# Order of the fill units, a latent reload in four transfers, and a held residual load in an eight-core encoder block

## The edit

The fill units run in the order v, gate a, gate b, u, q. The reload is cut in four transfers of 1 MB, tied to units 126, 131, 139 and 144; the first two wait for the last scores, the third also for threshold 6. The four transfers with the second half of the residual's columns wait for the fourth WO block. Input tiles 2 and 3 wait for the third and fourth quarter of the first weights in place of the second and third.

```diff
-    FILL_COLS = [C_Q + k * 512 ...] + [C_U ...] + [C_V ...] + [C_GA ...] + [C_GB ...]
+    FILL_COLS = [first + k * 512 for first in (C_V, C_GA, C_GB, C_U, C_Q) for k in range(4)]
...
             if 2 <= T < 4:
-                sp.wait_ge(d_wk[T - 1], 16)
+                sp.wait_ge(d_wk[T], 16)
...
+        reload_at = {NU_SC + 3: 2, NU_SC + 8: 3, NU_SC + 16: 0, NU_SC + 21: 1}
         for u in range(NU):
-            if u == NU_SC + 14:
-                sp.wait_ge(p_S, NI)
-                sp.wait_ge(v_M, 7)
-                sp.wait_ge(d_cs, 16)
-                sp.dma_start(out=cT, in_=c_d).then_inc(d_cs, 16)
+            if u in reload_at:
+                cc = reload_at[u]
+                if cc == 2:
+                    sp.wait_ge(p_S, NI)
+                    sp.wait_ge(d_cs, 16)
+                if cc == 0:
+                    sp.wait_ge(v_M, 7)
+                sp.dma_start(out=cT[:, cc, :], in_=c_d[:, cc, :]).then_inc(d_cs, 16)
             sp.wait_ge(a_fe, u + 1)
-            sp.dma_start(out=fill_dram(u), in_=(bounceb if u < 64 else bounce)[u % 4])...
+            sp.dma_start(out=fill_dram(u), in_=(bounce if u < 96 else bounceb)[u % 4])...
...
         sp.dma_start(out=g2, in_=g2bc_d).then_inc(d_g2, 16)
+        sp.wait_ge(d_WO[3], 16)
         for q in range(4):
             sp.dma_start(out=hT[:, 2 * q:2 * q + 2, 1024:2048], ...)
...
-                if 64 <= u < 96:      # TensorE: the v units
+                if u < 32:
...
-        pe.wait_ge(d_cs, 32)
+        pe.wait_ge(d_cs, 80)
```

More of the change, by code:

```diff
@@ L332, in build_program @@
     NU, NI = 160, items_before(8)
-    FILL_COLS = [C_Q + k * 512 for k in range(4)] + [C_U + k * 512 for k in range(4)] + [C_V + k * 512 for k in range(4)] + [C_GA + k * 512 for k in range(4)] + [C_GB + k * 512 for k in range(4)]
+    FILL_COLS = [first + k * 512 for first in (C_V, C_GA, C_GB, C_U, C_Q) for k in range(4)]
     NU_SC = 123
@@ L349, in fill_dram @@
         if p < 4:
-            return q_d[p * 4 + c, :, tsl]
-        if p < 8:
-            return u_d[(p - 4) * 4 + c, :, tsl]
+            return v_d[u % 8, :, p * 512:(p + 1) * 512]
         if p < 12:
-            return v_d[u % 8, :, (p - 8) * 512:(p - 7) * 512]
-        return g_d[(p - 12) * 4 + c, :, tsl]
+            return g_d[(p - 4) * 4 + c, :, tsl]
+        if p < 16:
+            return u_d[(p - 12) * 4 + c, :, tsl]
+        return q_d[(p - 16) * 4 + c, :, tsl]
     def out_place(k):
@@ L385, in sp_program @@
         sp.dma_start(out=admb, in_=admb_d).then_inc(d_c, 16)
+        reload_at = {NU_SC + 3: 2, NU_SC + 8: 3, NU_SC + 16: 0, NU_SC + 21: 1}
         for u in range(NU):
-            if u == NU_SC + 14:
-                sp.wait_ge(p_S, NI)
-                sp.wait_ge(v_M, 7)
-                sp.wait_ge(d_cs, 16)
-                sp.dma_start(out=cT, in_=c_d).then_inc(d_cs, 16)
+            if u in reload_at:
[6 more added lines that the diff above has]
+                sp.dma_start(out=cT[:, cc, :], in_=c_d[:, cc, :]).then_inc(d_cs, 16)
             sp.wait_ge(a_fe, u + 1)
-            sp.dma_start(out=fill_dram(u), in_=(bounceb if u < 64 else bounce)[u % 4]).then_inc(d_fe[u % 4], 16)
+            sp.dma_start(out=fill_dram(u), in_=(bounce if u < 96 else bounceb)[u % 4]).then_inc(d_fe[u % 4], 16)
         for s in range(4):
@@ L902, in evict_fill @@
                 if u < 32:
[L903 to L909, removed]
+                    c = u % 8 * 4 + u // 8
+                    if u >= 4:
+                        act.wait_ge(a_vq, u - 3)
                     act.activation(out=bounce[u % 4], in_=ps[6 + u % 2][:, :], func=AF.Gelu_apprx_tanh, accum_out=vsum[:, c:c + 1]).then_inc(a_fe, 1)
                     act.wait_ge(a_fe, u + 1)
-                    if u >= 65:
-                        act.wait_ge(a_vq, u - 64)
+                    if u >= 1:
+                        act.wait_ge(a_vq, u)
                     act.activation(out=sqv, in_=bounce[u % 4], func=AF.Square, accum_out=vsq[:, c:c + 1]).then_inc(a_vq, 1)
-                else:
-                    if u < 100:
-                        act.wait_ge(a_vq, u - 67)
-                    act.activation(out=bounce[u % 4], in_=ps[6 + u % 2][:, :], func=AF.Sigmoid).then_inc(a_fe, 1)
+                elif u < 96:
+                    if u < 36:
+                        act.wait_ge(a_vq, u - 3)
+                    act.activation(out=bounce[u % 4], in_=ps[6 + u % 2][:, :], func=AF.Sigmoid).then_inc(a_fe, 1)
+                elif u < 128:
+                    act.activation(out=bounceb[u % 4], in_=ps[6 + u % 2][:, :], func=AF.Gelu_apprx_tanh).then_inc(a_fe, 1)
+                else:
+                    act.copy(out=bounceb[u % 4], in_=ps[6 + u % 2][:, :]).then_inc(a_fe, 1)
                 evicted.up()
```

## The computation

```python
xn = rms_norm(h, norm1_g)
z_a, q, c_kv, q_idx, k_idx, w_idx, gates = split(xn @ w_in)
y_a = spatial_gating_unit(gelu(z_a), ...)          # z_a = u | v; u * (W_s layernorm(v) + b)
y_b = indexer_sparse_attention(q, rms_norm(c_kv), q_idx, k_idx, w_idx, w_uk, w_uv)  # top 256 keys
g_a, g_b = split(sigmoid(gates))
h = h + (g_a * (y_a @ w_oa) + g_b * (y_b @ w_ob)) @ w_out
hn = rms_norm(h, norm2_g)
h = h + (silu(hn @ w_ff_gate) * (hn @ w_ff_up)) @ w_ff_down
return rms_norm(h, final_g)
```

## Baseline

| | |
|---|---|
| median of 3 runs | 2896.47 us (2893.66 to 2896.97) |
| the profiled execution | 2903.78 us, span of its slowest core (7) 2902.7 us |
| spans of cores 0 to 7 | 2878.2, 2881.8, 2885.4, 2890.9, 2883.7, 2876.0, 2899.2, 2902.7 us |
| TensorE matmuls busy | 2764.1 us (95%), granted clock 0.989 on core 7 |
| VectorE, ScalarE busy | 1400.1 us (48%), 1162.5 us (40%) |
| fill units on TensorE | from 301.8 to 1059.0 us |
| load of one `w_in` panel, issue to landing | 22.7 us, median |
| load of one `w_out` block, issue to landing | 75.3 us, median of 4 |
| residual load of 1 MB between 1750 and 2000 us | 44.7 us, median of 6 |
| mean DMA share between 1855 and 1900 us | 0.99 |

### One profiled run, no edit

The page is one execution under the profiler, slowest core; times in us unless marked ns, Lnnn a source line. Parts: engine busy times, 40 slices in busy tenths (PEclk is TensorE's granted clock), DMA queues, the critical chain, the costliest instruction groups (busy, mean ns, idle before and its releaser), DMA issues.

```text
span 2902.7 us, 54383 instructions; the slowest of 8 cores (2876.0 to 2902.7 us)
## 1 busy us (share of the span) xinstructions
PE 2764.1 (95%) x18770; PEld 1436.3 (49%) x18770; DVE 1400.1 (48%) x2566; ACT 1162.5 (40%) x2081; POOL 167.3 (6%) x141
## 2 busy tenths in 40 slices
PE   4999999999999899999999999979999999999998
PEld 2554333333334348888888444434444444444443
DVE  3771587769595938888877332232012112101115
ACT  4771577778875137777788100022000000000002
POOL 1110000000000000000000000000000000000000
PEclk9999999999999999999999999989999999999999
DMA  8668244457656952323121999936747666473792
GB/s 210 186 156 143 50 71 77 80 96 110 97 99 123 194 145 46 75 46 75 31 75 13 175 151 172 174 59 73 86 67 80 79 81 84 59 87 54 84 113 116
DMA packets 297094, 289.91 MB, mean 100 GB/s; under 512 B 44800, under 2 KB 261888, under 8 KB 289920
## 3 DMA queue, kind: packets, MB, share of 16 engines
q0 software_dynamic: 215264, 147.43, 42.2%
q1 hardware_dynamic: 81568, 139.00, 16.6%
HBM read 383.49 MB, written 50.33 MB: 149 GB/s over the span
## 4 chain that ended last, share of the span: by engine, by line
PE 89%; DMA 3%; DVE 3%; ACT 2%; issue 2%; another core or an unknown queue 1%; DVEq 0%; POOL 0%; ACTq 0%; POOLq 0%; SPq 0%
PE ps L106 50%; PE ps L605 14%; PE ps L734 4%; PE ps L602 4%; PE ps L556 4%; PE ps L704 4%; PE ps L722 4%; PE ps L619 3%; DMA arena<-w_in 2%; PE ps L639 2%; PE ps L533 1%; DMA arena<-w_ob 1%; ACT arena L983 1%; DVE arena L1122 1%
## 5 line engine op out<-in xcount | busy, mean ns | idle before, releaser
L106 PE MATMUL ps<-arena 128*128 128x512 bf16 (+1 forms) x8256 | 1503.4, 340 | 23.8 <-DMA arena<-w_out 15.0
L106 PEld LDWEIGHTS ps<-arena 128*128 128x128 bf16 x8256 | 732.9, 98 | 760.5 <-issue 35.1
L605 PE MATMUL ps<-arena 128*128 128x512 bf16 x2048 | 473.8, 385 | 11.4 <-ACT arena L918 5.1
L1122 DVE TENSOR_SCALAR_CACHE_REDUCE arena<-arena 128x512 bf16<-128x512 f32 (+7 forms) x160 | 418.0, 2613 | 19.8 <-DVE arena L1116 1.3
L936 ACT ACTIVATE arena<-ps,arena 128x512 bf16<-128x512 f32 x576 | 360.6, 693 | 147.9 <-PE ps L619 126.5
L983 ACT ACTIVATE arena<-ps 128x512 bf16<-128x512 f32 x576 | 339.1, 599 | 105.2 <-PE ps L722 80.8
L1013 ACT ACTIVATE arena<-ps 128x512 f32<-128x512 f32 x88 | 52.5, 597 | 795.9 <-PE ps L106 795.9
L1304 DVE TENSOR_TENSOR arena<-ps,arena 128x512 bf16<-128x512 f32 x88 | 60.9, 692 | 542.7 <-PE ps L106 542.7
L605 PEld LDWEIGHTS ps<-arena 128*128 128x128 bf16 x2048 | 192.3, 99 | 261.9 <-issue 58.2
L1229 DVE TENSOR_TENSOR arena<-arena 128x512 bf16<-128x512 bf16 x576 | 234.5, 420 | 63.5 <-ACT arena L983 45.5
L734 PE MATMUL ps<-arena 128*128 128x129 bf16 x2304 | 230.2, 222 | 11.1 <-DVE arena L1229 9.7
(11 more groups left out here) (138 smaller groups left out, 1640.0 us busy)
## 6 DMA issues: line engine op xcount, KB each, us to landing
arena<-w_in POOLq DMA_DIRECT2D x22, 2048.0 KB, 22.7
arena<-x_all SPq DMA_DIRECT2D x38, 1024.0 KB, 6.7
arena<-w_ff_gate POOLq DMA_DIRECT2D x22, 1024.0 KB, 17.0
arena<-w_ff_up POOLq DMA_DIRECT2D x22, 1024.0 KB, 21.5
arena<-w_ff_down POOLq DMA_DIRECT2D x12, 1536.0 KB, 21.9
g_s<-arena SPq DMA_DIRECT2D x64, 256.0 KB, 5.1
arena<-g_s SPq DMA_DIRECT2D x64, 256.0 KB, 9.6
v_s<-arena SPq DMA_DIRECT2D x32, 256.0 KB, 3.8
```

Source lines behind the costliest of these rows:

```text
L106: last = pe.matmul(out, lhsT=lhsT(kc), rhs=rhs(kc), start=kc == 0, stop=kc == n - 1)
L605: mm = pe.matmul(ps[6 + u % 2][:, :], lhsT=WF[u // 8 % 2][:, kc, c * 128:(c + 1) * 128], rhs=xnT[:, kc, th * 512:(th + 1) * 512], start=kc ...
L1122: dve.tensor_scalar(out=Mtm[:, 0:nk], in0=sc[:, 0:nk], scalar1=mid[:, c], scalar2=0.0, op0=ALU.is_gt, op1=ALU.add, accum_out=cnt[:, cc]).t ...
```

## Expected

TensorE, busy 95% of the span, sets the time; slowest core wins 15.0 + 2.6 + 9.0 + 3 - 2 = about 28 us, leaving the slowest near 2877 in the profile, about 21 under 2896.5; predicted 2875 us, range 2866 to 2888.

## Timing with the edit

The kernel now needs 0.82% less time.

The changed kernel took 2872.94 us (median of 4 runs, 2872.4 to 2873.27), the kernel before 2896.72 us beside it (2893.66 to 2899.91). The ratio is 0.9918, with a 95% interval of 0.99 to 0.9935: 23.8 us less. The profiled execution took 2872.8 us, and its cores spanned 2866.8, 2866.0, 2867.4, 2870.7, 2866.3, 2867.7, 2866.0 and 2871.6 us. The spread over the cores fell from 26.7 us to 5.6. In the experiments' sessions, unlike in this one, many executions (most in session 1, few in session 2), those of the kernel before too, had one or more pairs of cores some 12 to 28 us longer at a lower granted clock early in the span, so totals of those sessions are read beside the cores at full clock, and executions in which a whole die was longer, or the total over 1.5% above the fastest of its kernel, are left out.

A forecast was written before the change was run, and what follows sets the result against it.

The forecast's parts named there:

- Residual stage: Slowest core's residual stage: 15.0 us wait for output weights goes, and 80 matmuls behind gain 2.6 us at full clock.
- Fills: Fill units, slowest core: eviction wait 5.1 us and input weight wait 3.9 us go, with 2 to 4 us of clock.
- The other cores: Whole span: cores that never waited for weights (2876 to 2885 us) win about 6 us, core 3 (2890.9) about 12.
- the smaller stores and the earlier, cut reload: End of fills: half-size stores and the reload in quarters from eleven units earlier remove both waits, 9.0 us.
- Prologue: Start of kernel: input tile 2 starts one weight quarter later; a loss of 2 us charged.
- The feared loss: Residual stage: held quarters take 45 us, TensorE waits some 25; prologue loses 8 more; about 2905 us; chance of slower 0.03.

The follow-up runs named there:

- the last: The changed kernel with input tiles 2 and 3 waiting for the second and third quarter of the first weights, as before; 2870.19 us, ratio 0.9938.

## Afterwards

### Why the prediction was right, and which steps of it were off

The total was right: 2875 us within 2866 to 2888 was forecast, and 2872.94 was measured, from 2896.72. Faster, at a chance of 0.92, came true.

**The main cause** is that waits on DMA left TensorE's path, two in the fills (one of them on every core) and one in the residual stage on the cores that had been slowest. In the profiled executions the slowest core won 31.1 us: 17.0 in the fills, 15.6 in the residual stage, less 1.4 in the prologue, with the last 970 us unchanged within 0.1. The forecast for that core was 28.

**Residual stage, forecast 15.0 us of waiting for the fourth block of output weights and 2.6 of clock behind it: the wait is gone, and 15.6 us were measured.** Of these, 14.4 were idle time and 1.2 clock (busy 824.1 us before, 822.9 after). On core 7 the block is asked for 60 us after its issue. In all 24 core executions profiled with the residual's second half issued ahead of its landing, it landed in 36.0 to 74.8 us, and the six over 60 waited by just the excess (74.8 us: 15.0; 67.5 us: 7.7). In all 40 profiled with that half held back until the block had landed, it landed in 35.0 to 52.9 us, where the forecast had worked out 52. So the mechanism was right for the late landings. The typical landing did not move, though: its median was 48.4 us without the hold and 48.2 with it. The Trainium skill, DMA: Bandwidth & Descriptors, section "Issuing engines are not separate DMA queues", says that transfers from any issuing engine run on the same 16 DMA engines and interleave; the trace agrees, with weights on GpSimd's queue and the residual on SyncE's, and a DMA share of 0.97 while the block that took 74.8 us was under way.

What the step left out is that the wait is a matter of chance from execution to execution. With the hold as the only change, the slowest core among those at full clock won 2.0 us (2883.1 to 2881.1), in a session where only 7 of 96 cores of the kernel before were over 6 us above the median core. With the new order of the fill units and the cut reload in place, adding the hold took the slowest core, in another session, from 2874.0 to 2868.8. Over all kernels, 32 of 294 cores without the hold were that far above the median, and 2 of 212 with it. The hold cuts off a tail, and the metric is the slowest of eight cores.

**Fills, forecast 9.0 us of waiting and 3 of clock on the slowest core: 17.0 measured. The clock is the term that was mis-sized.** The two waits, 5.1 us for an eviction and 3.9 for weights, went but for 0.7 us, and idle time fell by 9.8 in all. The same 3850 or so matmuls were busy for 732.7 us before and 725.5 after: 7.2 us of clock where 3 had been put. The granted clock had been 0.91 and 0.94 in the two stretches from 950 to 1045 us behind and between the waits, and is now 1.00. Not all of the gain lies there: 3.5 us were won before the panel of weights that is issued at 898.5 us, ahead of both waits (596.7 us after the first fill matmul before, 593.2 after). The sum had no term for this. The traces show one part of it: TensorE waited 2.8 us for the first threshold in all 24 core executions profiled with the old order of units, at 350 to 382 us, and in none of the 40 with the new one. How the order brings that about was not tested. With the new order and the cut reload as the only changes, the median core came 12.2 us below the kernel before.

**The other cores won more than forecast.** The forecast gave 6 us to the cores at 2876.0 to 2885.4 us, which were said never to have waited for weights, and 12 to the one at 2890.9, core 3. They won 8.3 to 18.0, and core 3 won 20.2. Three of those five had waited for input weights, 3.4, 3.3 and 1.3 us, which the forecast missed, and all five had the eviction wait, 5.2 to 7.3 us: their fills came down by 10.6 to 15.9 us. By the forecast's own terms cores 2 and 3 would have ended at 2879, not at the 2877 that it states. That the total of 2875 came within 2 us is in part luck: this slip and the rounding behind it made up for gains that were put too low.

**Why those waits went: the forecast put it on both the smaller stores and the earlier, cut reload, without a share.** With the reload put back in one piece the fills took 745.1 to 747.8 us and ScalarE waited 8.3 to 10.1 us for a store of 128 KB (10.6 to 12.7 for one of 256 KB before). With the old order put back they took 744.8 to 750.0 us, with up to 4.7 us of waiting for weights. With both changed they took 739.6 to 741.9 on undisturbed cores. So the cut removes the wait for the stores behind the reload, and the smaller stores do not; the order removes the wait for the first threshold and most of the lateness of the weights. Each undone costs the median core 4 to 5 us. Whether it is the larger stores that made the weights late was not tested apart from the order.

**Prologue, a loss of 2 us forecast for input tiles that wait one weight quarter longer: right within 1 us.** The first projection started at 43.35 us in the median of the cores, 41.95 before: 1.4 us later. The chain of waits of core 7 in the changed kernel shows the load behind which it stands, issued 2.9 us later than before and landed 1.4 us later:

```profile
27.50 9.05 DMA arena<-x_all
```

With those two waits as before, the median core was 2865.7 us, against 2868.7 for the whole change in another session: this part of the change costs time, and the rest would do better without it.

**The feared loss** was that held residual quarters would take 45 us each, as under contention, and stall TensorE by 25 us. The four held ones took 8.5 to 28.5 us on the eight cores. VectorE waited for one on four cores, 3.5 to 6.7 us, and not on core 7; the stage from the latents to the second norm was 851.7 to 852.8 us on the seven other cores, so it can have cost TensorE some 1 us at most. The quarters were not released near 1888 us but at 1858.3 to 1874.9.

### What to carry to other kernels

A large transfer on the queue that also drains a small ring of buffers is a wait for whoever fills them, and stores of half the size hardly shortened it here; cut it up and place the pieces between stores. Before moving a load, work out how long after its issue the engine asks for it (here 60 us) and compare that with the spread of landing times, not with one: a metric that takes the slowest of eight cores is set by the tail. A gap on TensorE can cost more than its length, as the clock behind it is lower: in one profile of the kernel with the changes to the fills alone, gaps of 4.1, 5.5 and 7.7 us lengthened their stage by 8, 9 and 12 us. Price both.

### What the runs showed of the hardware that had not been expected

With the waits on DMA gone TensorE runs into VectorE: it now waits 1.5 us for the last threshold, six of the eight cores take 741.4 to 741.5 us in the fills, and the chain of waits after the change runs through the threshold's passes on core 7:

```profile
1019.89 4.50 DVE arena L1127 x2
1025.34 2.36 DVE arena L1135
```

Time taken from the fills ahead of that threshold would probably be lost to this wait; that was not tried.

In the experiments' sessions pairs of cores ran part of the first stage at a low clock, in the profiles of all the experiments but the last, and by its mean clock (0.983 on such pairs) in the kernel before too. With one reload of 4 MB, core 2 and core 0 of the same die, 60 to 240 us:

```profile
60.00:240.00 180.00, 172.50 (x1061) 92.32 (x1080) 118.64 (x188) 114.35 (x217) 17.96 (x10) 0.84 0.52 150
```

```profile
60.00:240.00 180.00, 173.72 (x1205) 94.48 (x1204) 116.39 (x201) 121.60 (x236) 33.07 (x12) 1.00 0.65 187
```

Core 2's fills began at 328.6 us, core 0's at 301.0: 27.6 us lost. Its count of 1061 matmuls against 1205 is a little too low, as some of its records are missing; core 3, the other of the pair, has 1082 at the same clock of 0.84. The Trainium skill, TensorE: Matmul & The Clock Gate, section "Seeing it yourself", tells of a limit that takes a whole die to 13/16 of the clock; in the changed kernel without the hold core 2 was indeed granted 0.81 from 80 to 200 us, but core 1 of its die 1.00, so here the measurement decides. What picks the pair was not found.
